# Gate and up products of a feed-forward layer as seven half-block products instead of eight

### What does this kernel compute?

```python
def merge_ffn(x, o_lru, o_nsa, o_mem, merge, p):
    z = (merge[:, :, 0] * (o_lru @ p['w_up_a']) + merge[:, :, 1] * (o_nsa @ p['w_up_b'])
         + merge[:, :, 2] * (o_mem @ p['w_up_m']))
    h = x + z @ p['w_o']
    f = rmsnorm(h, p['norm_ffn'])
    return h + (jax.nn.silu(f @ p['w_ffn_gate']) * (f @ p['w_ffn_up'])) @ p['w_ffn_down']
```

### Which lines change?

Gate and up weights of 128 outputs each are taken as a 2 x 2 block matrix (gate and up by even and odd contraction tiles), and the normalised input as a 2 x 2 block matrix (even and odd contraction tiles by two halves of 516 columns). Their product is formed with seven block products in the Winograd form of Strassen's scheme. Four of the seven weight operands are sums that VectorE forms from the raw weights; the seven input operands are formed once, before the first iteration. Some of the output sums are made by accumulating one product on another in PSUM, the rest by ScalarE copies and VectorE additions. High and low weights get a ring of four places of 128 x 512, and the sums share the memory of the low parts. The eight PSUM banks are one tensor. The feed-forward iterations are written out on every engine.

```diff
-    U_O, U_F, G_O, G_F = 8, 16, 16, 24
-    NG = 20
+    U_O, U_F, G_O = 8, 16, 16
     NST = 5
-    xa_hi, xa_lo, raw, w_hi, w_lo, z = up
+    HT, CH = T // 2, T // 4
+    NV7 = 7
+    VA, VD = 0, 3
+    NC, NPR = 18, 7
+    V_OF = (0, 1, 4, 3, 5, 2, 6)
+    xa_hi, xa_lo, raw, w_hi, w_lo, z, w_sum = up
...
+        bank = ctx.enter_context(nc.psum_tensor("tl_bank", [P, 8, 512], F32))
+        acc = [bank[:, 0:3], bank[:, 3:6]]
...
+        VW = NV7 * HT
+        v_hi = [flat(x_hi)[:, 0:VW], flat(x_lo)[:, 0:VW], flat(xa_hi)[:, 0:VW], flat(xa_hi)[:, KT * T - VW:]]
+        v_lo = [flat(x_hi)[:, VW:2 * VW], flat(x_lo)[:, VW:2 * VW], flat(xa_lo)[:, 0:VW], flat(xa_lo)[:, KT * T - VW:]]
...
+        fw_hi = w_hi[:].rearrange("p s (x k) m -> p (s x) k m", x=2)
+        fw_lo = w_lo[:].rearrange("p s (x k) m -> p (s x) k m", x=2)
+        fw_sum = w_sum[:].rearrange("p s (x k) m -> p (s x) k m", x=2)
...
+        def gate_up(n):
+            t = tmp[:, 1 + 2 * (n % 2)], tmp[:, 2 + 2 * (n % 2)]
+            return t[0][:, 0:HT], t[0][:, HT:], t[1][:, 0:HT], t[1][:, HT:]
+        def bank_of(n, r):
+            return (0 if n % 2 == 0 else 3, 1, 2)[(0, 1, 0, 2, 0, 2, 0)[r]]
+        def acc_of(n, r):
+            b = 2 * bank_of(n, r)
+            return bank[:, b:b + 2, 0:CH]
+        def first_of(n):
+            return NC * (n // 2) + NPR * (n % 2)
+        def slot_free(eng, c):
+            p = c - 4
+            if p < 0:
+                eng.wait_ge(mm_done, G_O + (7 if c < 2 else 8))
+            elif p % NC < 2 * NPR:
+                eng.wait_ge(p_mm, 2 * NPR * (p // NC) + p % NC + 1)
+            else:
+                eng.wait_ge(d_mm, 16 * (p // NC) + 4 * (p % NC - 2 * NPR + 1))
...
+        def block_of(x, half):
+            return raw[:, x].rearrange("p (k t) m -> p t k m", t=2)[:, half]
+        def w_source(c):
+            r = c % NC
+            if r < 2 * NPR:
+                r %= NPR
+                if r in (0, 1, 6):
+                    return block_of(0 if r < 2 else 1, 0 if r == 0 else 1)
+                return fw_sum[:, c % 4]
+            j, x = (r - 2 * NPR) // 2, r % 2
+            return raw[:, j, 4 * x:4 * x + 4]
...
             def w_load(u):
                 src = d["w_up"][2 * u + 1] if u < U_O else d["w_o"][u - U_O] if u < U_F else d["w_ff"][u - U_F]
-                if u >= 3:
+                if 3 <= u < U_F + 2:
                     sp.wait_ge(wlo_done, u - 1)
+                elif u >= U_F + 2:
+                    sp.wait_ge(flo, NC * ((u - U_F) // 6) + (0, 7, 14)[(u - U_F) % 6 // 2])
                 sp.dma_start(raw[:, u % 2], src).then_inc(wr_in[u % 2], 16)
...
+            def copy_p1(n):
+                act.wait_ge(p_mm, NPR * n + 1)
+                if n >= 2:
+                    act.wait_ge(pev_d, 4 * n - 4)
+                if n == 0:
+                    act.wait_ge(sum_done, 6)
+                act.activation(halves(gate_up(n)[0]), acc_of(n, 0), ACT.Copy).then_inc(pev_a, 1)
+            def copy_u2(n):
+                act.wait_ge(p_mm, NPR * n + 3)
+                if n >= 2:
+                    act.wait_ge(ub_done, n - 1)
+                act.activation(halves(gate_up(n)[1]), acc_of(n, 2), ACT.Copy).then_inc(pev_a, 1)
+            def copy_p5(n):
+                act.wait_ge(p_mm, NPR * n + 4)
+                if n >= 2:
+                    act.wait_ge(alo_done, n - 1)
+                if n == 0:
+                    act.wait_ge(ss_mm, 1)
+                act.activation(halves(gate_up(n)[3]), acc_of(n, 3), ACT.Copy).then_inc(pev_a, 1)
...
+            def a_high(n):
+                i, j = n // 2, n % 2
+                act.wait_ge(ub_done, n + 1)
+                act.wait_ge(pev_d, 4 * n + 4)
+                if i:
+                    act.wait_ge(d_mm, 16 * (i - 1) + 8 * (j + 1))
+                act.activation(a_hi[j], tmp[:, 2 + 2 * j], ACT.Copy).then_inc(ahi_done, 1)
+            def pair(n):
+                c = first_of(n)
+                if n:
+                    copy_p1(n)
+                    w_high(c + 4)
+                w_high(c + 5)
+                copy_u2(n)
+                w_high(c + 6)
+                if n:
+                    sigma_a(n)
+                copy_p5(n)
+                if n == 0:
+                    act.activation(halves(rstd[:, 0:HT]), bank[:, 6:8, 0:CH], ACT.Sqrt, bias=per["eps"][:, 0:1], scale=1.0 / D)
+                    act.activation(halves(rstd[:, HT:]), bank[:, 2:4, 0:CH], ACT.Sqrt, bias=per["eps"][:, 0:1],
+                                   scale=1.0 / D).then_inc(rt_done, 1)
+                w_high(c + 7)
+                w_high(c + 8)
+                if n == 0:
+                    sigma_a(n)
+                w_high(c + 9)
+                sigma_b(n)
+                w_high(c + 10)
+                a_high(n)
...
+            def w_low(c):
+                if c >= NC * FFG:
+                    return
+                pool.wait_ge(fhi, c + 1)
+                pool.tensor_tensor(fw_lo[:, c % 4], w_source(c), fw_hi[:, c % 4].bitcast(F32), ALU.subtract).then_inc(flo, 1)
+            def weigh_a(n):
+                g_a, _, u_a, _ = gate_up(n)
+                pool.wait_ge(sga, n + 1)
+                pchains[0] += 1
+                pool.tensor_tensor(g_a, g_a, u_a, ALU.mult).then_inc(pch, 1)
+                pool.wait_ge(pch, pchains[0])
+                pool.tensor_tensor(g_a, g_a, rstd[:, 0:HT], ALU.mult).then_inc(wa_done, 1)
...
+            def pair(n):
+                c = first_of(n)
+                if n:
+                    w_low(c + 4)
+                w_low(c + 5)
+                w_low(c + 6)
+                if n:
+                    weigh_a(n)
+                w_low(c + 7)
+                w_low(c + 8)
+                w_low(c + 9)
+                if n == 0:
+                    weigh_a(n)
+                w_low(c + 10)
+                a_low(n)
...
+            def product(n, r, pairs=range(4)):
+                c, v = first_of(n) + r, V_OF[r]
+                pe.wait_ge(flo, c + 1)
+                a = acc_of(n, r)
+                for p in pairs:
+                    if n == 0:
+                        if v < VD:
+                            pe.wait_ge(vf_lo, 2 * p + (1 if v == 0 else 2))
+                        else:
+                            pe.wait_ge(vt_lo, p + 1)
+                    for x, (wt, xv) in enumerate(((fw_hi, v_hi), (fw_hi, v_lo), (fw_lo, v_hi))):
+                        for b in range(2):
+                            mm = pe.matmul(a[:, b], wt[:, c % 4, p, :], xv[p][:, v * HT + b * CH:v * HT + (b + 1) * CH],
+                                           start=r in (0, 1, 3) and p == 0 and x == 0,
+                                           stop=p == 3 and x == 2, skip_group_check=r not in (0, 1, 3))
+                if p == 3:
+                    mm.then_inc(p_mm, 1)
...
+            def pair(n):
+                i, j = n // 2, n % 2
+                if n == 0:
+                    pe.wait_ge(ev_done, G_O + 7)
+                    product(n, 0)
+                    pe.wait_ge(ev_done, G_O + 8)
+                    product(n, 1, range(3))
+                    pe.wait_ge(pev_a, 1)
+                    product(n, 2, range(3))
+                    product(n, 3, range(3))
+                    product(n, 1, (3,))
+                    product(n, 2, (3,))
+                    product(n, 3, (3,))
+                    row_sums()
+                else:
+                    if j == 0:
+                        pe.wait_ge(d_ev, 16 * i - 1)
+                    elif i == 0:
                         pe.wait_ge(rt_done, 1)
...
+                    else:
+                        pe.wait_ge(pev_d, 8 * i)
+                    product(n, 0)
+                    if j == 0:
+                        pe.wait_ge(d_ev, 16 * i)
+                    else:
+                        pe.wait_ge(pev_d, 4 * n - 3)
+                    product(n, 1)
+                    pe.wait_ge(pev_a, 3 * n + 1)
+                    product(n, 2)
+                    if j == 1:
+                        pe.wait_ge(pev_d, 4 * n - 1)
+                    product(n, 3)
+                pe.wait_ge(pev_a, 3 * n + 2)
+                product(n, 4)
+                pe.wait_ge(pev_a, 3 * n + 3)
+                product(n, 5)
+                pe.wait_ge(pev_d, 4 * n + 2)
+                product(n, 6)
+            def down(i):
+                for q in range(16):
+                    j, m = q // 8, q % 8
+                    if m % 4 == 0:
+                        c = NC * i + 2 * NPR + q // 4
+                        pe.wait_ge(flo, c + 1)
+                    if m == 0:
+                        pe.wait_ge(alo_done, 2 * i + j + 1)
+                    if q < 2:
+                        pe.wait_ge(pev_d, 8 * i + (5, 7)[q])
+                    else:
+                        pe.wait_ge(d_ev, 16 * i + q - 1)
+                    for x, (wt, xa) in enumerate(((fw_hi, a_hi), (fw_hi, a_lo), (fw_lo, a_hi))):
+                        for b in range(NCH):
```

(128 more changed lines are left out.)

271 lines of the change are left out of this document (147 added, 124 removed).

### What did one profiled run look like?

The page is one execution under the profiler, slowest core; times in us unless marked ns, Lnnn a source line. Parts: engine busy times, 40 slices in busy tenths (PEclk is TensorE's granted clock), DMA queues, the critical chain, the costliest instruction groups (busy, mean ns, idle before and its releaser), DMA issues. The chain is left out here.

```text
span 2566.5 us, 37757 instructions
## 1 busy us (share of the span) xinstructions
PE 2386.2 (93%) x14375; PEld 2178.3 (85%) x14375; DVE 1102.1 (43%) x1982; ACT 714.9 (28%) x1315; POOL 654.8 (26%) x395
## 2 busy tenths in 40 slices
PE   7998877989989989989967899999999999999999
PEld 7997547878889778889856576999999999999999
DVE  5476013535346474465436211863433333333333
ACT  5222011233243544644434100432211111111111
POOL 2113101112211011010013130234444343444343
PEclk9998689999999999999879999999999999999999
DMA  5324425225423131120035343632111111111112
GB/s 180 107 95 146 136 58 167 73 70 180 135 75 114 40 101 44 41 87 28 21 113 131 123 122 99 231 142 84 50 42 49 41 49 41 49 41 49 41 49 82
DMA packets 135387, 226.31 MB, mean 88 GB/s; under 512 B 30842, under 2 KB 93178, under 8 KB 134652
## 3 DMA queue, kind: packets, MB, share of 16 engines
q1 hardware_dynamic: 117596, 190.98, 24.0%
q0 software_dynamic: 5664, 21.79, 2.4%
q10 hardware_dynamic: 12000, 11.80, 1.6%
HBM read 176.80 MB, written 55.08 MB: 90 GB/s over the span
## 5 line engine op out<-in xcount | busy, mean ns | idle before, releaser
L1129 PE MATMUL att_facc<-h_hi,att_w_hi 128*128 128x344 f32 x960 | 337.5, 352 | 57.7 <-DVE att_zf L1309 44.6
L1129 PE MATMUL att_facc<-h_lo,att_w_hi 128*128 128x344 f32 x960 | 314.9, 328 | 0.0
L1129 PE MATMUL att_facc<-h_hi,att_w_lo 128*128 128x344 f32 x960 | 314.5, 328 | 0.0
L2299 PE MATMUL tl_acc<-tl_x_hi,up_w_hi 128*128 128x344 f32 x1248 | 265.3, 321 | 2.5 <-ACT tl_tmp L2197 1.3
L2299 PE MATMUL tl_acc<-tl_x_lo,up_w_hi 128*128 128x344 f32 x1248 | 265.0, 321 | 0.0
L2299 PE MATMUL tl_acc<-tl_x_hi,up_w_lo 128*128 128x344 f32 x1248 | 263.7, 320 | 0.0
L2264 POOL TENSOR_TENSOR up_w_lo<-up_raw,up_w_hi 128x1024 fp32r<-128x1024 f32 x64 | 153.8, 2404 | 425.0 <-ACT up_w_hi L2204 425.0
L1129 PEld LDWEIGHTS att_facc<-h_hi,att_w_hi 128*128 128x128 f32 x960 | 187.7, 196 | 72.3 <-DVE att_zf L1309 42.2
L1167 ACT ACTIVATE att_pr<-att_S,att_nmx 128x63 f32<-128x63 f32 (+8 forms) x192 | 109.9, 572 | 469.0 <-DVE att_nmx L1328 468.7
L1024 POOL TENSOR_TENSOR att_w_lo<-att_raw,att_w_hi 128x1024 fp32r<-128x1024 f32 x40 | 97.9, 2449 | 558.6 <-ACT att_w_hi L1162 558.6
L2425 DVE TENSOR_TENSOR up_z<-tl_acc,up_z 128x1032 f32<-128x1032 f32 x176 | 216.9, 1232 | 48.1 <-PE tl_acc L2354 47.1
(11 more groups left out here) (381 smaller groups left out, 4562.0 us busy)
## 6 DMA issues: line engine op xcount, KB each, us to landing
up_raw<-in_w_ff SPq DMA_DIRECT2D x66, 512.0 KB, 3.6
z<-att_zf SPq DMA_DIRECT2D x120, 172.0 KB, 4.0
att_raw<-in_w_in SPq DMA_DIRECT2D x40, 512.0 KB, 4.2
tl_tmp<-z SPq DMA_DIRECT2D x24, 516.0 KB, 6.0
fr_raw<-in_w_in SPq DMA_DIRECT2D x14, 512.0 KB, 5.0
zn<-fr_x SPq DMA_DIRECT2D x10, 516.0 KB, 2.9
fr_x<-in_xT SPq DMA_DIRECT2D x8, 644.0 KB, 10.2
up_raw<-in_w_up ACTq DMA_DIRECT2D x10, 512.0 KB, 3.8
```

Of the source, the lines that this page charges most:

```text
L1129: mm = pe.matmul(facc[:, 0:CW], w[:, u % 2, k, :], h[:, k, c * CW:(c + 1) * CW], start=(x == 0), stop=(x == 23))
L2299: mm = pe.matmul(a[:, c, 0:CW], wt[:, s, k, :], x[:, x0, c * CW:(c + 1) * CW], start=first and n == 0, stop=last and n == 2)
```

### How fast was the old version?

| what | value |
|---|---|
| time, median of 3 executions | 2572.58 us (2570.32 to 2573.19) |
| span of the profiled execution | 2566.5 us |
| TensorE matmuls busy | 2386.2 us, 93% of the span, 14375 matmuls |
| VectorE busy | 1102.1 us, 43% |
| ScalarE busy | 714.9 us, 28% |
| GpSimd busy | 654.8 us, 26% |
| chain that ended last: gate, up and projection matmuls of the tail | 26% of the span |
| chain that ended last: down matmuls | 10% of the span |

### Did it help?

Slower: a run takes 1.4% more time than it did.

The changed kernel takes 2606.28 us (median of 4, 2601.43 to 2610.83) against 2572.89 us: 1.0139 of the time before, 95% interval 1.0122 to 1.0155. It is slower. The profiled execution took 2601.43 us, span 2599.1 us, 32.6 us over the span before.

A forecast was written before the change was run, and what follows sets the result against it. The prediction took TensorE, issuing without a gap in the feed-forward stage, as the bound. 54 us gained less 11 x 1.9 + 3 = 24 us exposed gave 30 us net: 2542 us, range 2523 to 2566.

The forecast's parts named there:

- The gain: Gate and up products: 288 matmuls at 157.8 ns become 336 at 120.5 ns, 4.9 us an iteration, 54 us in all.
- the added work runs beside TensorE: Feed-forward iterations: sums and splits overlap TensorE, with VectorE at 39 us and GpSimd at 31 us of about 65.
- some 0.5 us at the joints: Feed-forward iterations: about 0.5 us exposed at the joints, part of the 1.9 us counted for each of 11 iterations.
- a half-size VectorE operation: Sums on VectorE: half size costs about half of the row of 1232 ns for 1032 columns.
- the ring of four places for weights: Gate and up weights: about 8.7 us from freed place to next use, against about 5 us for sum, copy and split.
- the 39 us forecast: VectorE's estimated work per iteration, 39 us of about 65.
- The weight sum that VectorE forms behind the thirteenth down product: Down products: this two-step sum delays an addition and so TensorE by about 1.4 us.
- The start: Before the first iteration: forming the seven input operands costs 3 us on the path.
- The rival to the forecast: Each of 22 pairs exposes a chain of about 3.5 us: 77 us lost against 54 gained, 2595 us; slower 0.09.

### Why was the prediction wrong?

The forecast was 30 us faster; the kernel is 33 us slower (2606.28 for 2572.89 us, ratio 1.0139, 1.0122 to 1.0155). The words used here: a pair is the seven products of a gate and an up tile, each iteration has an even and an odd pair, their joint is where the odd one begins to wait for what the even one left, and the down stage is the sixteen down products behind them.

**The gain was sized right.** It was put at 4.9 us an iteration, 54 us in all, from 258-column matmuls at 120.5 ns. They take 120 to 121 ns, and where nothing waits the fourteen products take 40.51 us for 45.47 us: 5.0 us an iteration. The clock and the weight loads take nothing from it there.

**The step that failed is that the added work runs beside TensorE, with "some 0.5 us at the joints" exposed.** It rested on two things: that a half-size VectorE operation costs half of the 1232 ns of an addition from PSUM, and that the ring of four places for weights leaves 8.7 us for a chain of sum, copy and split of 5 us. The first nearly holds for an operation alone (0.69 us). With both inputs in SBUF, and GpSimd reading SBUF beside it, an operation takes 1.42 us on the mean and up to 2.0 us (2.9 us with some ScalarE copies moved); the row it was priced from reads one input from PSUM, and such operations stay at 0.70 us. In one iteration VectorE was busy 47.8 us for the 39 us forecast. The second left out that ScalarE's queue holds the copies TensorE waits for behind copies that wait for VectorE. So the joint lost 3.7 us in each of ten iterations, 37 us against the 5.5 us forecast.

**Main cause, with the runs that show it.** TensorE waits for chains of VectorE additions that GpSimd's reads lengthen and that a fixed queue order puts ahead of what TensorE needs. With GpSimd's splits of these weights turned into writes that read nothing (and take 0.53 for 1.4 us), order untouched, the two pairs fell from 44.2 to 41.0 us and the kernel by 27 us, to 2579.1 us. With all the work kept and the queues rearranged so that the slow additions stand in no chain, the pairs took 40.51 us and the kernel 2575.08 us. Either takes most of the joint's loss away. So neither the order nor the contention is the cause by itself. Moving one ScalarE copy alone left a wait and brought the clock down behind it (pairs 45.2 us, kernel 2616.3 us). The Trainium skill, VectorE: DVE Perf Modes, section The TRN2 errata, gives a float32 addition of two tensors of 512 elements as 691 ns; the trace agrees (692 ns) for an addition that GpSimd leaves alone.

**The weight sum that VectorE forms behind the thirteenth down product was priced at 1.4 us.** Its wait is 0.8 us. With the sum moved behind the sixteenth the median was 7 us lower, 2599.26 us, but in the profiled execution the down stages gave back 0.6 us and the pairs took 0.8 us more. The down stage as a whole lost 2.5 us an iteration (26.6 for 24.2 us), 27 us in all against the 15 us forecast: its third product also waits 0.9 to 1.7 us for VectorE, which still adds for the pair. The forecast had no such term.

**The start was priced at 3 us and costs 21 us.** The time to the first down product grew by 16.4 us where 5 us less were due. In the first two pairs TensorE waits 6.8 us, for weights and, with those made earlier, for the last operands; and 9.1 us in the second, behind a reciprocal of 6.6 us that the kernel before also had, off the path: with most of it left out, 3.4 us came back. About 5 us more, an estimate, go to the lower clock behind these waits (granted clock 0.87 in these two pairs). The rest of the start was not taken apart.

Together: 37 + 27 + 21 us lost, 1.5 us ahead of the tail and 1 us behind the last product, against 55 us gained; between the two profiled executions 32.6 us were measured.

**The rival to the forecast named much of the mechanism** (one exposed chain of sum, copy and split of 3.5 us per pair, 77 us in all, 2595 us; 0.09 for slower): an exposed chain of that length is there, 3.7 us, but only at every second pair, and the down stage and the start pay the rest. That its time came within 11 us of the measured one is in part luck.

**Not causes.** The clock's fall at the joint: filling the wait with matmuls kept the clock whole there and left the time at 2607.8 us. The missing loops: the kernel before with its loops written out took 2572.4 us.

The scheme itself pays: with the queues rearranged, the weight sum behind the sixteenth down product and the start's order changed, it takes 2546.28 us, 0.9893 of the time before (0.9864 to 0.9922).

### What carries over to other kernels?

A cheaper matmul count is worth its price only if each engine's queue is followed in order: list for each copy that TensorE waits for what stands ahead of it on its engine, and what that waits for. Price an addition by where its inputs lie and by what GpSimd does at that moment, not by its size alone; when the trace before has no row of that kind, leave room for two or three times its time (here 0.70 us alone, 1.42 us on the mean and 2.0 us at most beside GpSimd's reads). And a reordering of the queues can be worth more than the arithmetic it serves: here 60 us for the same work, against 55 us of arithmetic.

### What did the runs show that was not expected?

- A wait of 1.99 us was followed by 3.4 us of TensorE at about half its clock in some iterations and not in others; the lost time did not add to the kernel's, since the next product had to wait anyway. Elsewhere it does add: with the queues of the pairs rearranged, six of ten down stages ran at a granted clock of 0.94 behind a wait of 1.8 us and took 1.3 us longer than the others.
- With one ScalarE copy moved earlier the kernel was 10 us slower. A weight sum came to stand where GpSimd reads (its first step took 2.91 us for 0.68 us), but the wait was no longer than before; in nine of ten iterations the clock fell behind it, and the next product took 4.3 to 5.3 us, against 3.0 us in the tenth.
- VectorE's operations with both inputs in SBUF are lengthened by GpSimd's reads (weight sums of 1111 and 1229 ns beside subtractions). With memsets in their place they take 689 and 682 ns; where one overlaps a memset, by 0.2 us, it takes 692 to 694 ns, but longer overlaps with a write did not occur.
